# Band attention: q, k and v split on GpSimd, and the end of a unit done for four units at once

**Trace summary.** One profiled execution on the slowest core, in us unless ns is written; L12 is line 12 of the kernel. 1 busy time (PEld: TensorE's weight loads), 2 busy tenths in 40 slices (PEclk: granted clock), 3 DMA queues, 4 the chain that ended last, 5 costly groups with the idle time before them and its releaser, 6 DMA issues. The chain is left out here.

```text
span 4034.1 us, 43088 instructions
## 1 busy us (share of the span) xinstructions
PE 3581.5 (89%) x17428; PEld 2900.6 (72%) x17428; DVE 1854.5 (46%) x3065; ACT 1100.8 (27%) x1854; POOL 348.8 (9%) x410
## 2 busy tenths in 40 slices
PE   8946779899999988999999799999958886779997
PEld 6833458688888876888888688788857763457776
DVE  2266644444444466444444440210059976533333
ACT  3211432211111123111111241221146654322222
POOL 0046300000000001000000030001000000001111
PEclk9977989899999999999999899999969985589999
DMA  3100022511111123111110332332143322231110
GB/s 122 37 6 12 6 99 94 172 47 48 47 48 52 56 75 120 55 50 48 47 47 27 112 120 103 121 110 81 64 133 77 91 67 79 90 132 63 56 68 21
DMA packets 217958, 293.22 MB, mean 73 GB/s; under 512 B 29056, under 2 KB 158872, under 8 KB 215680
## 3 DMA queue, kind: packets, MB, share of 16 engines
q1 hardware_dynamic: 205264, 249.36, 20.2%
q0 software_dynamic: 10192, 32.71, 2.1%
q10 hardware_dynamic: 2304, 8.39, 0.5%
HBM read 226.13 MB, written 66.25 MB: 72 GB/s over the span
## 5 line engine op out<-in xcount | busy, mean ns | idle before, releaser
L120 PE MATMUL bank<-n_hi,gate_up_lo 128*128 128x512 f32 x1408 | 547.8, 389 | 0.2 <-DVE n_lo L143 0.2
L122 PE MATMUL bank<-n_hi,gate_up_hi 128*128 128x512 f32 x1408 | 547.7, 389 | 0.0
L121 PE MATMUL bank<-n_lo,gate_up_hi 128*128 128x512 f32 x1408 | 547.7, 389 | 0.0
L1344 DVE TENSOR_TENSOR ff_acc<-ff_acc,bank 128x1024 f32<-128x1024 f32 x352 | 418.4, 1218 | 28.9 <-PE bank L122 5.6
L1332 DVE TENSOR_TENSOR ff<-silu,bank 128x512 f32<-128x512 f32 x88 | 60.5, 688 | 624.2 <-PE bank L122 611.0
L120 PEld LDWEIGHTS bank<-n_hi,gate_up_lo 128*128 128x128 f32 x1408 | 264.3, 188 | 55.3 <-issue 0.4
L122 PEld LDWEIGHTS bank<-n_hi,gate_up_hi 128*128 128x128 f32 x1408 | 264.3, 188 | 54.8
L121 PEld LDWEIGHTS bank<-n_lo,gate_up_hi 128*128 128x128 f32 x1408 | 264.3, 188 | 54.8
L120 PE MATMUL bank<-down_hi,ff_lo 128*128 128x512 f32 x704 | 277.2, 394 | 17.0 <-DVE ff_acc L1344 8.5
L121 PE MATMUL bank<-down_lo,ff_hi 128*128 128x512 f32 x704 | 275.8, 392 | 0.0
L122 PE MATMUL bank<-down_hi,ff_hi 128*128 128x512 f32 x704 | 275.8, 392 | 0.0
(11 more groups left out here) (348 smaller groups left out, 7177.9 us busy)
## 6 DMA issues: line engine op xcount, KB each, us to landing
pw_stage<-in_w_in SPq DMA_DIRECT2D x56, 512.0 KB, 4.4
ff_stage<-in_w_gate SPq DMA_DIRECT2D x44, 512.0 KB, 3.9
ff_stage<-in_w_up SPq DMA_DIRECT2D x44, 512.0 KB, 5.3
ff_stage<-in_w_down SPq DMA_DIRECT2D x44, 512.0 KB, 3.5
x_ring<-in_x SPq DMA_DIRECT2D x16, 512.0 KB, 3.4
x_res<-in_x SPq DMA_DIRECT2D x16, 512.0 KB, 3.4
h<-x_res ACTq DMA_DIRECT2D x16, 512.0 KB, 2.6
z<-h SPq DMA_DIRECT2D x16, 512.0 KB, 3.9
```

The costliest lines, as they stand in the source:

```text
L120: e.matmul(out, lhs[1], rhs[0], start=first, stop=False)
L121: e.matmul(out, lhs[0], rhs[1], start=False, stop=False)
L122: return e.matmul(out, lhs[0], rhs[0], start=False, stop=last)
L1344: e.tensor_tensor(both, both, banks[pair][:, :, :], ALU.add).then_inc(*added.up())
```

**Old kernel.**

- runs: 4046.93, 4043.64, 4025.35 us, median 4043.64 us
- profiled execution: 4035.85 us, span 4034.1 us
- granted TensorE clock, mean: 0.925 of full speed
- TensorE (PE) busy: 3581.5 us, 89%
- VectorE (DVE) busy: 1854.5 us, 46%
- ScalarE (ACT) busy: 1100.8 us, 27%
- GpSimd (POOL) busy: 348.8 us, 9%
- attention: first and last product of scores, start: 2952.5 us, 3296.1 us

**Task.**

```python
def one_chunk(args):
    c, q_blk = args
    start = c * CHUNK
    k_blk = lax.dynamic_slice_in_dim(k_pad, start, BAND, axis=2)
    v_blk = lax.dynamic_slice_in_dim(v_pad, start, BAND, axis=2)
    sc = jnp.einsum('bhqd,bhkd->bhqk', q_blk, k_blk).astype(jnp.float32) * scale + bias
    valid = (start - left + kj) >= 0
    sc = jnp.where(valid, sc, -1e30)
    pr = jax.nn.softmax(sc, axis=-1)
    return jnp.einsum('bhqk,bhkd->bhqd', pr.astype(v_blk.dtype), v_blk)
```

**Patch.** The split of the first head stays on ScalarE and VectorE, but goes by quarters of the tokens, k, q and v of one quarter before the next. The split of heads 1 to 7 goes to GpSimd, both parts, also by quarters, and TensorE waits for the quarter it needs and not for the whole head. The products with v of four units are written side by side in one bank. ScalarE then copies one half of all four out of PSUM, VectorE adds the other half and multiplies by four reciprocals in one instruction each, and GpSimd multiplies by the gate.

```diff
-        lo_half = c.sb(st, "lo_half", [P, 2, AD])
-        mx = c.sb(st, "mx", [P, 8, 3])
+        lo_half = c.sb(st, "lo_half", [P, 4, 4, AD])
+        mx = c.sb(st, "mx", [P, 8, 2])
+        rc = c.sb(st, "rc", [P, 2, 4])
...
+            def split_first(n):
+                ns, ms = slice(n * W5, (n + 1) * W5), slice(4 * n, 4 * n + 4)
+                e.wait_ge(*src_in(4))
+                e.activation(k_hi[:, 0, ns], k_src[:, ns], ACT.Copy).then_inc(*high0.up())
+                e.activation(q_st[:, 0, ns], q_src[:, ns], ACT.Copy).then_inc(*high0.up())
+                e.wait_ge(*v_in(1))
+                e.activation(v_hl[:, 0, ms, :, 0, :], v_src[:, ms, :, :], ACT.Copy).then_inc(
+                    *high0.up())
+
+            for n in range(4):
+                split_first(n)
+            for u in range(n_units + 5):
...
+                if u >= 8 and u % 4 == 0:
+                    g = u // 4 - 2
+                    e.wait_ge(*valued(4 * g + 4))
+                    if g >= 4:
+                        e.wait_ge(*att_out(g - 3))
+                    e.activation(lo_half[:, g % 4, :, :], bank(6 + g % 2).rearrange(
+                        "p (m c) -> p m c", m=4)[:, :, AD:P], ACT.Copy).then_inc(*halved.up())
+
+        def gpsimd(e):
             def split(h, piece):
-                what, n = divmod(piece, 4)
+                n, what = divmod(piece, 3)
                 i, ns, hp, low = h % 2, slice(n * W5, (n + 1) * W5), h // 2, slice(AD, P)
                 if what == 0:
-                    e.wait_ge(*k_high(4 * h + n + 1))
+                    e.wait_ge(*src_in(4 * h + 4))
+                    if n == 0 and h >= 2:
+                        e.wait_ge(*scored(16 * (h - 1)))
+                    e.tensor_copy(k_hi[:, i, ns], k_src[:, ns]).then_inc(*k_high.up())
+                    e.wait_ge(*k_high(4 * h + n - 3))
                     low_part(e, k_lo[:, i, ns], k_src[:, ns], k_hi[:, i, ns]).then_inc(*k_low.up())
                 elif what == 1:
-                    e.wait_ge(*q_high(4 * h + n + 1))
+                    e.tensor_copy(q_st[:, i, ns], q_src[:, ns]).then_inc(*q_high.up())
+                    e.wait_ge(*q_high(4 * h + n - 3))
                     low_part(e, q_st[low, i, ns], q_src[low, ns], q_st[low, i, ns]).then_inc(
                         *q_low.up())
+                    e.wait_ge(*q_low(4 * h + n - 3))
                 elif h % 2 == 0:
                     ms = slice(4 * n, 4 * n + 4)
-                    e.wait_ge(*v_high(4 * hp + n + 1))
+                    if n == 0:
+                        e.wait_ge(*v_in(hp + 1))
+                        if hp >= 2:
+                            e.wait_ge(*valued(16 * (2 * (hp - 2) + 2)))
+                    e.tensor_copy(v_hl[:, hp % 2, ms, :, 0, :], v_src[:, ms, :, :]).then_inc(
+                        *v_high.up())
+                    e.wait_ge(*v_high(4 * hp + n - 3))
                     low_part(e, v_hl[:, hp % 2, ms, :, 1, :], v_src[:, ms, :, :],
                              v_hl[:, hp % 2, ms, :, 0, :]).then_inc(*v_low.up())
+
+            for u in range(n_units + 5):
+                _, piece = step(u)
+                if piece:
+                    split(*piece)
+                if u >= 8 and u % 4 == 0:
+                    g = u // 4 - 2
+                    h, qt = units[4 * g]
+                    hp, i, rows = h // 2, h // 2 % 2, slice(AD * (h % 2), AD * (h % 2 + 1))
+                    if h % 2 == 0 and qt == 0:
+                        e.wait_ge(*ag_in[i](hp // 2 + 1))
+                        if hp >= 2:
+                            e.wait_ge(*att_st[i](hp // 2))
+                    e.wait_ge(*scaled(g + 1))
+                    e.tensor_tensor(o[:, i, qt:qt + 4, rows], lo_half[:, g % 4, :, :],
+                                    ag[:, i, qt:qt + 4, rows], ALU.mult).then_inc(*att_out.up())
...
+        def vector(e):
+            def split_first(n):
+                ns, ms, low = slice(n * W5, (n + 1) * W5), slice(4 * n, 4 * n + 4), slice(AD, P)
+                e.wait_ge(*high0(3 * n + 1))
+                low_part(e, k_lo[:, 0, ns], k_src[:, ns], k_hi[:, 0, ns]).then_inc(*low0.up())
+                e.wait_ge(*high0(3 * n + 2))
+                low_part(e, q_st[low, 0, ns], q_src[low, ns], q_st[low, 0, ns]).then_inc(*low0.up())
+                e.wait_ge(*high0(3 * n + 3))
+                low_part(e, v_hl[:, 0, ms, :, 1, :], v_src[:, ms, :, :],
+                         v_hl[:, 0, ms, :, 0, :]).then_inc(*low0.up())
...
-                if 2 <= u < n_units + 2:
-                    m = u - 2
-                    e.wait_ge(*exped(m + 1))
-                    e.reciprocal(mx[:, m % 8, 2:3], mx[:, m % 8, 1:2]).then_inc(*recip.up())
-                if u >= 4:
-                    m = u - 4
-                    h, qt, nk, k0, W = geometry(m)
-                    hp, y, pb = h // 2, m % 2, bank(6 + m % 2)
-                    i, rows = hp % 2, slice(AD * (h % 2), AD * (h % 2 + 1))
-                    e.wait_ge(*valued(m + 1))
-                    e.tensor_copy(lo_half[:, y, :], pb[:, AD:P]).then_inc(*halved.up())
-                    e.wait_ge(*halved(m + 1))
-                    e.tensor_tensor(lo_half[:, y, :], lo_half[:, y, :], pb[:, 0:AD],
-                                    ALU.add).then_inc(*summed.up())
-                    e.wait_ge(*summed(m + 1))
-                    if h % 2 == 0 and qt == 0:
-                        e.wait_ge(*ag_in[i](hp // 2 + 1))
-                        if hp >= 2:
-                            e.wait_ge(*att_st[i](hp // 2))
-                    e.scalar_tensor_tensor(
-                        o[:, i, qt, rows], lo_half[:, y, :], mx[:, m % 8, 2:3], ag[:, i, qt, rows],
-                        ALU.mult, ALU.mult).then_inc(*att_out.up())
+                if 5 <= u and u % 4 == 1 and u // 4 <= n_groups:
+                    g = u // 4 - 1
+                    e.wait_ge(*exped(4 * g + 4))
+                    if g >= 2:
+                        e.wait_ge(*scaled(g - 1))
+                    e.reciprocal(rc[:, g % 2, :], mx[:, 4 * (g % 2):4 * (g % 2) + 4, 1]).then_inc(
+                        *recip.up())
+                if u >= 8 and u % 4 == 0:
+                    g = u // 4 - 2
+                    half = lo_half[:, g % 4, :, :]
+                    e.wait_ge(*halved(g + 1))
+                    e.tensor_tensor(half, half, bank(6 + g % 2).rearrange(
+                        "p (m c) -> p m c", m=4)[:, :, 0:AD], ALU.add).then_inc(*summed.up())
+                    e.wait_ge(*summed(g + 1))
+                    e.wait_ge(*recip(g + 1))
+                    e.tensor_tensor(half, half, spread(rc[:, g % 2, :], AD), ALU.mult).then_inc(
+                        *scaled.up())
 
         def tensor(e):
             for u in range(n_units + 4):
                 if u < n_units:
                     h, qt, nk, k0, W = geometry(u)
                     i = h % 2
-                    if qt == 0:
-                        e.wait_ge(*k_low(4 * h + 4))
-                        e.wait_ge(*q_low(4 * h + 4))
+                    if qt % 4 == 0:
+                        for ready in k_split(h, qt // 4):
+                            e.wait_ge(*ready)
...
-                if u >= 4:
+                if 4 <= u:
                     m = u - 4
                     h, qt, nk, k0, W = geometry(m)
-                    hp, x = h // 2, m % 3
+                    hp, x, g = h // 2, m % 3, m // 4
                     e.wait_ge(*ET_low(m + 1))
-                    if h % 2 == 0 and qt == 0:
-                        e.wait_ge(*v_low(4 * hp + 4))
-                    if m >= 2:
-                        e.wait_ge(*summed(m - 1))
+                    if h % 2 == 0 and qt % 4 == 0:
+                        e.wait_ge(*v_split(hp, qt // 4))
+                    if m % 4 == 0 and g >= 2:
+                        e.wait_ge(*summed(g - 1))
                     for j in range(nk):
                         for half in (ET_lo, ET_hi):
                             done = e.matmul(
-                                bank(6 + m % 2)[:, 0:P], half[:, x, j * P:(j + 1) * P],
+                                bank(6 + g % 2)[:, m % 4 * P:(m % 4 + 1) * P], half[:, x, j * P:(j + 1) * P],
                                 v_hl[:, hp % 2, k0 + j, h % 2, :, :].rearrange("p a c -> p (a c)"),
                                 start=j == 0 and half is ET_lo,
                                 stop=j == nk - 1 and half is ET_hi)
                     done.then_inc(*valued.up())
 
-        c.stage(sync=sync, scalar=scalar, vector=vector, tensor=tensor)
+        c.stage(sync=sync, gpsimd=gpsimd, scalar=scalar, vector=vector, tensor=tensor)
```

More of the change, by code:

```diff
@@ L1660, in band_attention @@
         o = c.sb(st, "att_sb", [P, 2, NT, P])
-        lo_half = c.sb(st, "lo_half", [P, 2, AD])
-        mx = c.sb(st, "mx", [P, 8, 3])
+        lo_half = c.sb(st, "lo_half", [P, 4, 4, AD])
+        mx = c.sb(st, "mx", [P, 8, 2])
+        rc = c.sb(st, "rc", [P, 2, 4])
         src_in, v_in = c.loads(2)
```

(44 more changed lines are left out.)

**Effect.** New time over old: 0.9855, so faster.

| | before | after |
|---|---|---|
| median of the runs | 4045.28 us | 3983.93 us |
| lowest to highest | 4025.35 to 4047.25 us | 3981.8 to 3986.55 us |
| profiled execution, span | 4034.1 us | 3980.1 us |
| attention: first to last bias step | 341.95 us | 279.55 us |

The ratio is 0.9855 (95% interval 0.9832 to 0.9877), 61 us less; 28 us were forecast. The gain lies in the attention. Its first bias step starts at 2955.16 us before and 2961.43 us after, its last at 3297.11 and 3240.98, so from first to last bias step it is 62.4 us shorter. Of the 6.3 us by which the first bias step comes later, 1.9 belong to the change: from the first split on ScalarE to the first bias step it takes 8.5 us before (from 2946.65) and 10.4 after (from 2951.02). The other 4.4 us arose in the stages ahead, which the change does not touch, and the spans of the two profiled executions differ by 54.0 us.

A forecast was written before the change was run, and what follows sets the result against it. The prediction took VectorE to bound the attention, with TensorE next: about 32 us gained, less 4 to 6 us, net about 28 us, likeliest time 4015 us, range 3996 to 4038.

The forecast's parts named there:

- which engine bounds, and which bounds next: In attention, VectorE bounds before; the change leaves it about 1.9 us a full unit, so TensorE becomes the bound.
- GpSimd keeps up: In the split of heads 1 to 7, GpSimd needs 21 to 31 us a head beside some 34 us of units.
- the sum from the pace of head 7: In attention, units of seven heads shrink by up to a seventh at the pace of piece-free head 7, about 32 us.
- roughly 310 us of units: Attention time taken as able to shrink: 344 us from first scores to last, less the start-up of the stage.
- yardstick: Pace of head 7 before, which has no pieces: 301 matmuls in 40 us with TensorE busy 38.33, against 259.
- the 32 us: Gain claimed in the attention for seven heads running at the pace of head 7, before deductions.
- the deduction for the common end: Once in four units VectorE waits for ScalarE's copy, holding up TensorE by some tenths of a us; part of 4 to 6 us.
- The other deduction: At the attention's start, the first v piece now waits early for its load; part of the 4 to 6 us.
- The rival, GpSimd slowing VectorE: In attention, GpSimd slows VectorE in SBUF or is itself slowed; kernel near 4070 us; slower by over 0.5%: 0.06.
- The 4 us a piece: Rival's case of slowed GpSimd: the three even heads that are split would take 48 us instead of 39.

**Why the direction was right and the size was half.**

**The main cause.** VectorE was the bound of the attention and is it no more; TensorE is. Before, VectorE was busy 37.65 of 40 us in head 4 and TensorE 33.99; after, TensorE is busy 33.35 of 35 us in head 2 and VectorE 26.11. A full unit took 2.25 to 3.09 us before in heads 2 to 6, and takes 2.33 us now, with a common end for four units 2.4 us on average. The attention shrank by 62.4 us in the traces (341.95 to 279.55 us from first to last bias step), and the median of the whole kernel by 61 us. Of the 62.4 us some 8 were a wait that occurs once and some 6 a spell of a low clock, both told below; the other 48, by this estimate, are the relief of VectorE, 5.6 to 7.5 us in each of heads 0 to 6. With the split on GpSimd alone the kernel took 4003.7 us, 41 us less; with the end for four units alone 4011.76 us, 33 us less. The two together gave 61 and not 74: both take from the same engine, and TensorE, busy 33.6 us in each of heads 1 to 6 after, ends what can be had.

**Right: which engine bounds, and which bounds next.** The prediction said that VectorE falls below TensorE and that TensorE then sets the pace. After the change VectorE waits 0.19 us for the scores of a unit, where TensorE had waited 0.56 us for VectorE.

**Right: GpSimd keeps up.** The prediction gave it two operations of about 1.3 us for a piece (a piece is a quarter of one of q, k and v), 21 to 31 us a head. They took 0.61 and 1.29 us, and with the gate GpSimd was busy 19.3 us in head 2 and 24.8 in head 3, where v is split as well. Heads 1 to 6, with a split going on, take 34.8 to 35.2 us (one 36.97), and head 7, without one, 32.80 us for one step less, a step being 2.05 us there: 34.9 us. So the split costs the path almost nothing.

**Wrong: the sum from the pace of head 7.** The step was "at that pace the roughly 310 us of units shrink by up to a seventh for seven heads, about 32 us". It fails three times. A seventh of 310 us is 44 us, and seven of eight heads of that are 39 us, not 32. The stretch was not 310 us either: the start-up was subtracted, but units were running from 2955.16 us on, so it was 342 us to the last bias step. And the pace was measured on head 4 alone, one of the two shortest. Head 7 took 33.85 us and a last step of about 2.33 us, 36.2 us. Seven heads at 36.2 us are 253.4 us; they took 308.1 us. The same yardstick, applied to the measured heads, gives 54.7 us. The other 7.7 of the 62.4 us are heads that ran faster than the yardstick, 34.9 us and not 36.2. So the term that was mis-sized is the 32 us; in its place 62.4 us were measured from first to last bias step.

**Wrong: heads 0 and 1 were not read.** They took 49.9 and 48.7 us against 41 to 42.5 for the others, and gave 28.8 of the 62.4 us. Some 8 us were a wait: ScalarE had a piece of head 1 in its order before the exponential, and stood 7.98 us until the load came, with TensorE idle behind it. In the kernel before with these pieces begun four units later, head 0 took 43.03 us and the attention was 7.6 us shorter, though the median of the whole time showed no clear difference. On GpSimd such waits held nobody up: it waited 87.9 us for loads, with TensorE nearly full. About 6 us more (head 1 with 48.72 against 42.54 for heads 3 and 5, which have the same pieces) went with a spell of TensorE at the lower of its two clocks, 0.50 of full speed from 3004.17 to 3024.65 us, which was not in the trace of after. Head 1 grew with the spell in the other kernels too: with the split alone a spell of 13.7 us goes with 4.2 us over heads 3 and 5, and, with one SBUF input less, one of 20.5 us with 7.7. The rest is about the relief that the other heads show. In head 0 the low clock from the start of the stage also lasted longer, 21.7 us behind the first bias step and not 10.0, and no run separates this from the wait: with a wait of 5.94 us put back into the kernel after, head 0 grew by 5.7 us, of which 3.6 stood at the wait and most of the rest in a spell of 6.8 us at 0.50 right behind it.

**Wrong in sign: the deduction for the common end.** The prediction took 4 to 6 us off, most of it because every fourth unit waits for ScalarE's copy of one half of the four outputs. The wait is there (0.75 us), and a unit with it takes 3.11 us, but the next takes 1.82: four units take 9.6 us. Four units of head 7 before took 9.8 us (2.33, 2.57, 2.33, 2.58). The yardstick already held a hold-up of that kind, and the new end made it smaller, not larger. The other deduction, that the first v piece of head 0 waits for its load, came true: 1.49 us, and the start-up of the stage grew by 1.9 us.

**The rival, GpSimd slowing VectorE, is real and small.** The 4 us a piece at which it would have turned the sign did not come, as a piece took 1.9 us. After, VectorE's multiplication by the four reciprocals, with both operands in SBUF, takes 0.425 us; 7 of the 32 met an instruction of GpSimd under way (5 a subtraction, 2 a copy) and took up to 1.55 us, 3.5 us more in all. Two of them made head 5 2 us longer than the rest. With the split alone, where each of the 128 units ends in such an instruction, 34 were held up (23 by a copy, 11 by a subtraction) and 12.3 us were lost in them; with the second operand taken from PSUM none was. This is what the Trainium skill says in "SBUF — State Buffer", section "Who interferes with whom": a VectorE instruction with two SBUF inputs contends with a GpSimd instruction that reads SBUF, and the order of issue decides which of the two is blocked. The trace agrees: with the split alone the blocked instruction ended 0.08 us after GpSimd's, and after, 0.28 us after it. The other order is there too: two subtractions of GpSimd that began 0.01 and 0.04 us behind such a multiplication took 1.56 and 1.53 us instead of 1.29. The bias step and the low part of the transposed tile, which have one input in PSUM, kept 820 and 814 ns beside 815 and 820 before. So the end for four units does two things, it saves instructions and it offers a quarter as many that GpSimd can hold up.

**Open.** What exactly brings the low-clock spell near the start of head 1. Two VectorE memsets that close the bias bands make a gap of TensorE there. In the five traces in which this gap was 1.29 to 1.69 us (before; before with the pieces of head 1 later; before with the memsets earlier; the split alone; the split alone with one SBUF input less) a spell of 13.7 to 20.5 us began within 2 us of its end, and with the memsets moved into head 0 the spell moved with them. In the three traces in which TensorE had no gap above 0.06 us there (after; after with the load wait put back; the end for four units alone) there was no such spell. But before had gaps of 1.34 to 1.36 us in heads 2 to 6 as well, and behind them only one spell, of 3.4 us in head 2, so the gap isn't shown to be enough, and no run takes it alone out of the kernel before. Whether the spells are in every execution isn't shown either, since one was profiled for each kernel.

**What to carry to other kernels.**

When an engine in a pipeline is relieved, take the time of every period (here every head) from the trace, first ones included, and subtract the time of a period that already lacks the work; a share of one steady stretch misses waits that occur once. Work that prepares the next period is best put on an engine that nobody in the pipeline waits for, since an in-order engine that waits for a load there holds up all who wait for it. If that engine is GpSimd, give VectorE's instructions beside it at most one input in SBUF, or make them few.

**What the runs showed of the hardware.**

- A VectorE instruction of 285 ns with two SBUF inputs took up to 1.40 us beside a GpSimd subtraction of 1.27 us, and up to 0.62 us beside a GpSimd copy of 0.61 us; with one input in PSUM all 128 took 279 to 284 ns.
- On GpSimd the copy of 128x512 into fp32r took 0.61 us, as ScalarE's (0.62), but the subtraction 1.29 us, against VectorE's 0.69.
- TensorE's granted clock fell to 0.50 in the middle of the stage, at a gap of 1.29 us before, and at one of 1.60 us with the memsets moved, and stayed there for 20.5 and 17.1 us though TensorE was then busy nearly all the time (14.69 of 15 us). In both a head was about 6 us longer (48.72 against 42.54, 55.74 against 49.90).
